# Latent attention's value product taken through the latents, in a hybrid decoder layer on eight cores

## The chip, the cores and the metric

One Trainium2 chip, all 8 of its cores (die 0: cores 0 to 3, die 1: cores 4 to 7). The metric is device time in microseconds of the slowest core, median of several runs. Each core computes 64 of the 256 tokens (core // 2) and, from the output projection on, half of the columns (core % 2). Nothing is exchanged between cores: what all tokens need, each core computes itself.

## The reference, cut to what matters

```python
proj = xn @ w_in                       # 2048 -> latents, NSA q, k, v, gates
cq  = rmsnorm(cq, mla_q_lat_g)
q   = (cq @ mla_w_uq).reshape(B, T, 16, 192)          # rank 512
ckv = rmsnorm(ckv, mla_kv_lat_g)                      # (1, 256, 512)
k_nope = (ckv @ mla_w_uk).reshape(B, T, 16, 128)
v      = (ckv @ mla_w_uv).reshape(B, T, 16, 128)
k = concatenate([k_nope, broadcast(kr)])
q = apply_rope(rmsnorm(q, g), ...); k = apply_rope(rmsnorm(k, g), ...)
o_mla = dense_causal_attention(q, k, v, 192 ** -0.5)  # softmax(q k^T) v
y_mla = o_mla @ w_proj_mla
# NSA branches (compressed, selected, window) -> y_nsa
h = x + (sig(g_mla) * y_mla + sig(g_nsa) * y_nsa) @ w_out
out = h + SwiGLU(rmsnorm(h))
```

All data is float32. Sixteen heads are treated as eight pairs.

## The kernel before

Every weight goes once from HBM through the core, in the order in which TensorE uses it: 620 units of at most 1024 columns on 128 partitions (512 KB), a unit being a few 128-row chunks of one weight tile. `schedule()` writes this list (`phase0`, `phase1`, `phase2`, then the rest), and beside it the steps that hang on a unit with a delay in units (`sc.add`, `sc.fill`, `sc.empty`). `Schedule.finish` sorts both by position and gives each engine its own sequence; `build()` walks it. SyncE (SP) only issues the loads, in order (L904).

Where a load may land is decided by `places`: it takes the piece of buffer that was freed first, and SP waits for the `used` signal of the unit that held it. The buffers are `sc.rooms`: 8 units of ring (`raw`), 2 units (`more_raw_116`), 6 units in `more_raw_117`, of which 3 open when the x input is done and 3 after the last scores; and late ones: `more_raw_118` (4 units, open when pair 7's values are made), `more_raw_119` and `whi_raw` (7 units together, open when `mla_uk_last` is used). As the loads are issued in order, one that waits holds all behind it.

Products of the x projection for all tokens and of `ckv` are made of split operands (`SPLIT`, L1605 to L1607): ScalarE rounds the weights to float32r (`whi`, L916), VectorE takes the rest (`wlo`, L1162), and three matmuls with 256 or 512 moving columns replace one. All other products are plain float32 (`x` 64 or 60 columns stationary, weights moving, L1615).

- Phase 0 (to about 335 us): the combined projection. The tiles for keys and values of all tokens alternate with those for the core's own queries and gates. The kv latents are scaled in `lat_kv` and turned into `ckvT_hi` and `ckvT_lo`.
- Phase 1 (the pair stage, about 338 to 495 us): ten slots. Slot p loads and multiplies for pair p the key weights (`uk`, 1 unit, 24 matmuls of 128x256), the value weights (`uv`, the same), the query weights (`uq`, 2 units, plain) and 5 units of the block compression (`fk`, `fv`, plain). Between them stand the turns of pair p-1's keys and queries (`turn_km` twice, `turn_q`), its scores (`S`, L1733), and for pair p-2 the turn of the probabilities (`turn_probs`) and the values (`OP`, L1770): 4 matmuls, `v_m` stationary, 64 columns of `pT` moving. ScalarE empties `uk` into `km` and takes the squares (L927); VectorE empties `uv` into `v_m` (`done_uv`, L1263); GpSimd makes the key norms (L1452, L1519) and the query step `q_norm` (L1539 to L1548): mean square plus eps, rotation, reciprocal root, its negative, then the signal `q_ready`, for which `turn_q` waits (L1716 in the function for TensorE).
- Phase 2 (from about 495 us): `w_proj_mla` (`om`) with the NSA attention between its units, `w_proj_nsa`, `w_out`, and the SwiGLU weights with 1024 KB a load. TensorE needs less time here than the loads do.

Loads, signals and buffers that the prediction speaks of:

```python
[(3 * UNIT, (jobs[-1]["scores"], "scored")), (3 * UNIT, *x_done)],              # more_raw_117
[(4 * UNIT, (jobs[PAIRS - 1]["values"], "valued")), (3 * UNIT, (w2v.last, "used"))],  # more_raw_118
[(2 * UNIT, (mla_uk_last, "used")), (2 * UNIT, (cmp_v, "free_dve"))],           # more_raw_119
[(HI_COLS, (mla_uk_last, "used"))],                                             # whi_raw
```

`mla_uk_last` was set to `uv.last`, the last unit that needs split weights.

## Time and profile before

| what | value |
|---|---|
| median of 3 runs | 985.55 us (984.62 to 1035.88) |
| the profiled execution | 984.66 us |
| its span, on the slowest core (7) | 982.3 us |
| spans of the other cores | 964.3 to 977.9 us |
| busy share of PE, PEld, DVE, ACT, POOL | 86%, 45%, 28%, 25%, 10% |
| HBM read | 313.11 MB, 319 GB/s over the span |
| share of the 16 DMA engines | 96.1% for the weights' queue |

The profiled execution took 984.66 us, 2.4 us more than the span between its first and last instruction. PE is TensorE with its matmuls, PEld its weight loads (they overlap), DVE VectorE, ACT ScalarE, POOL GpSimd. The granted clock is TensorE's, as a share of 2.4 GHz. A timeline's duration of one matmul overlaps the next: what a row of matmuls costs is read from the distance of the starts. A float32 matmul has two records where its two halves are recorded (x8 for 4 matmuls), a transpose has one.

### The profile page before, as it was taken

The page shows a single profiled execution, that of the slowest core. Times are in us where ns is not written, and L with a number is a line of the kernel's source. Part 1 is how long each engine was busy: PE and PEld are TensorE (multiplying, and loading weights), DVE is VectorE, ACT ScalarE, POOL GpSimd, SP SyncE. Part 2 cuts the span into 40 slices and gives each one's busy share as a digit, 9 for nine tenths or more (in the row PEclk, how much of TensorE's full clock was granted, in tenths as well). Part 3 has the DMA queues.
Part 4 walks back from the last instruction along what each step waited for, and adds up shares of the span by engine and source line. Part 5 has one row for each costly group of instructions (what it writes and reads, how often), then busy time and mean ns, then how long its engine had stood idle before and what let it go on. Part 6 is the DMA issues. An engine that isn't in the chain of part 4 may idle for free.

```text
span 982.3 us, 10958 instructions; the slowest of 8 cores (964.3 to 982.3 us)
## 1 busy us (share of the span) xinstructions
PE 840.5 (86%) x4186; PEld 445.2 (45%) x4186; DVE 272.9 (28%) x548; ACT 248.4 (25%) x531; POOL 95.6 (10%) x186
## 2 busy tenths in 40 slices
PE   8999999999999999999999999766666666666665
PEld 5666677766666557678445543211111111111211
DVE  5334543343233343463433321111111111111000
ACT  6423333334233433433223321110000000000000
POOL 2100021511000423232100000000000000000000
PEclk9999999999999988888899999999999999999999
DMA  9999999999999998886999999999999999999997
GB/s 269 300 308 330 322 314 282 310 332 332 326 342 327 333 328 265 260 265 229 299 339 320 332 335 348 328 338 351 346 330 347 343 337 341 345 347 334 342 347 268
DMA packets 73662, 314.09 MB, mean 320 GB/s; under 512 B 8335, under 2 KB 8591, under 8 KB 57547
## 3 DMA queue, kind: packets, MB, share of 16 engines
q1 hardware_dynamic: 73531, 312.88, 96.1%
q10 hardware_dynamic: 80, 0.52, 0.2%
q8 instruction: 33, 0.54, 0.2%
q14 instruction: 18, 0.15, 0.0%
HBM read 313.11 MB, written 0.26 MB: 319 GB/s over the span
## 4 chain that ended last, share of the span: by engine, by line
PE 51%; DMA 43%; issue 2%; ACT 2%; DVE 1%; SPq 1%; POOLq 0%; POOL 0%; DVEq 0%; ACTq 0%
DMA more_raw<-w_half 23%; PE ps L1615 22%; DMA whi_raw<-w_half 10%; PE ps L1605 7%; PE ps L1607 6%; PE ps L1606 6%; DMA raw<-w_half 3%; PE ps L1733 3%; DMA more_raw<-w_shared 3%; PE ps L1587 3%; DMA raw<-w_shared 2%; PE ps L1770 2%; DMA x_raw<-xT 2%; ACT whi L916 1%; SPq L904 0%
## 5 line engine op out<-in xcount | busy, mean ns | idle before, releaser
L1615 PE MATMUL ps<-more_raw,hS 128*64 128x512 f32 x448 | 111.4, 620 | 56.2 <-DMA more_raw<-w_half 56.2
L1605 PE MATMUL ps<-whi,xT_hi 128*128 128x384 f32 (+2 forms) x320 | 120.6, 377 | 6.9 <-DVE wlo L1162 4.2
L1607 PE MATMUL ps<-whi,xT_lo 128*128 128x384 f32 (+2 forms) x320 | 116.6, 364 | 0.0
L916 ACT ACTIVATE tmp<-ps 64x512 f32<-64x512 f32 (+2 forms) x71 | 33.4, 470 | 291.1 <-PE ps L1615 288.9
L1162 DVE TENSOR_TENSOR wlo<-raw,whi 128x1024 fp32r<-128x1024 f32 (+2 forms) x64 | 71.7, 1125 | 80.7 <-ACT whi L916 80.5
L1615 PEld LDWEIGHTS ps<-more_raw,hS 128*64 128x64 f32 x448 | 29.2, 139 | 133.2 <-DMA more_raw<-w_half 72.8
L916 ACT ACTIVATE whi<-raw 128x1024 fp32r<-128x1024 f32 (+2 forms) x64 | 62.1, 973 | 81.6 <-DMA raw<-w_shared 79.3
L1606 PE MATMUL ps<-wlo,xT_hi 128*128 128x512 f32 (+2 forms) x212 | 78.2, 369 | 0.0
L1605 PEld LDWEIGHTS ps<-whi,xT_hi 128*128 128x128 f32 x320 | 60.4, 189 | 38.5 <-issue 25.7
L1615 PE MATMUL ps<-raw,xS 128*64 128x512 f32 (+2 forms) x344 | 74.6, 552 | 0.0
L1607 PEld LDWEIGHTS ps<-whi,xT_lo 128*128 128x128 f32 x320 | 60.4, 189 | 6.5
L1615 PE MATMUL ps<-raw,hS 128*64 128x512 f32 x144 | 34.9, 604 | 22.7 <-DMA raw<-w_half 22.7
L1162 DVE TENSOR_TENSOR more_wlo<-more_raw,whi 128x768 fp32r<-128x768 f32 (+2 forms) x32 | 34.0, 1068 | 60.4 <-ACT whi L916 60.2
L916 ACT ACTIVATE whi<-more_raw 128x768 fp32r<-128x768 f32 (+2 forms) x32 | 29.7, 935 | 62.8 <-DMA more_raw<-w_shared 62.6
L1615 PE MATMUL ps<-more_raw,xS 128*64 128x512 f32 (+2 forms) x200 | 45.3, 557 | 0.0
L1606 PEld LDWEIGHTS ps<-wlo,xT_hi 128*128 128x128 f32 x212 | 40.3, 190 | 4.5
L1605 PE MATMUL ps<-whi,ckvT_hi 128*128 128x256 f32 x128 | 40.4, 316 | 0.7 <-DVE wlo L1162 0.7
L1424 DVE TENSOR_TENSOR ff_g<-ps,tmp 64x512 f32<-64x512 f32 x11 | 7.5, 683 | 118.7 <-ACT tmp L916 118.7
L1615 PE MATMUL ps<-whi_raw,hS 128*64 128x512 f32 x112 | 27.1, 604 | 14.0 <-DMA whi_raw<-w_half 14.0
L1607 PE MATMUL ps<-whi,ckvT_lo 128*128 128x256 f32 x128 | 39.0, 304 | 0.0
L1615 PEld LDWEIGHTS ps<-raw,xS 128*64 128x64 f32 x344 | 22.6, 136 | 35.7 <-issue 35.6
L1606 PE MATMUL ps<-more_wlo,xT_hi 128*128 128x384 f32 (+2 forms) x108 | 38.3, 354 | 0.0
(261 smaller groups left out, 1062.1 us busy)
## 6 DMA issues: line engine op xcount, KB each, us to landing
more_raw<-w_half SPq DMA_DIRECT2D x80, 1024.0 KB, 32.9
raw<-w_shared SPq DMA_DIRECT2D x130, 512.0 KB, 11.6
more_raw<-w_shared SPq DMA_DIRECT2D x91, 512.0 KB, 12.8
raw<-w_half SPq DMA_DIRECT2D x27, 1024.0 KB, 33.4
raw<-w_shared SPq DMA_DIRECT2D x66, 384.0 KB, 10.6
whi_raw<-w_half SPq DMA_DIRECT2D x18, 1024.0 KB, 33.3
more_raw<-w_shared SPq DMA_DIRECT2D x46, 384.0 KB, 10.7
whi_raw<-w_shared SPq DMA_DIRECT2D x15, 512.0 KB, 18.3
```

The source lines that it names most:

```text
L916: return nc.scalar.activation(dst, src, ACT.Copy, **kw)
L1162: nc.vector.tensor_tensor(raw_of(u, wlo), raw_of(u, raw), hi_of(u).bitcast(F32), ALU.subtract).then_inc(sem["lo"], 1)
L1424: nc.vector.tensor_tensor(ff_g[:, s["n"] % 2, :], ps[s["tile"].banks[0]][TOP, :], tmp[TOP, s["tmp"], :], ALU.add).then_inc(sem["free_dve"], 1)
L1587: return nc.tensor.transpose(dst, src, ident[0:rows, 0:rows])
L1605: nc.tensor.matmul(dst, x_hi, w_hi, start=first and not (shared and t), stop=False, skip_group_check=shared)
L1606: nc.tensor.matmul(dst, x_hi, w_lo, start=False, stop=False, skip_group_check=shared)
L1607: ins = nc.tensor.matmul(dst, x_lo, w_hi, start=False, stop=last, skip_group_check=shared)
L1615: ins = nc.tensor.matmul(dst, x, w_hi, start=c0 + c < 2, stop=c0 + c >= tile.chunks - 2, skip_group_check=True)
L1733: return nc.tensor.matmul(dst, l, r, skip_group_check=True, **kw)
L1770: return nc.tensor.matmul(dst, l, r, skip_group_check=True, **kw)
```

## The change

Values are no longer made for all tokens from the latents. For each pair the probabilities are first multiplied with the scaled latents (`latent`: 8 matmuls, 128x128 of `lat_kv` stationary, 128 columns of `pT` moving, into all 512 columns of bank 5), ScalarE copies the result to `utS` (128x512), and then the value weights are applied to it, unsplit (8 matmuls, the weights 128x128 stationary, 64 columns of `utS` moving). The value weights of pair p are now loaded in slot p+2 and pass neither ScalarE nor VectorE; the copy into `v_m` is gone. `lat_kv` must live through phase 1 and moves to 64 KB, `vc_in` moves to 44 KB, so that one of the three early units of `more_raw_117` opens only when `vc_in` has been turned. `mla_uk_last` is now `uk.last`. The second `turn_km` and `turn_q` move behind the key weights. GpSimd rotates the queries first and signals `q_roped`, for which `turn_q` waits; `q_ready` is waited for by VectorE before it forms the negative maximum of the scores.

```diff
-    nsa_q_norm = sc.add(t.last, 3, Step("q_norm", ("q_ready",), which="nsa", p=None, of=t.done))
+    nsa_q_norm = sc.add(t.last, 3, Step("q_norm", ("q_roped", "q_ready"), which="nsa", p=None, of=t.done))
...
+        if which == "mla":
+            job["latent"] = Step("latent", ("gathered", "ut_out"), job=job)
+            job["values"] = Step("values", ("o_free",), job=job)
+            job["read"] = (job["latent"], "gathered")
...
-            uv = Tile("ckv", [("mla_w_uv", 2 * p * DV, 2 * DV)], RANK // P, 4, odd)
...
+        if two:
+            sc.add(phase1[-1], 0, two["job"]["latent"])
+            for c in range(RANK // P):
+                sc.made[f"ut{two['p']}", c] = (two["job"]["latent"], "ut_out")
+        if one:
+            one["turn_k"].append(sc.fill(phase1[-1], 0, "turn_km", "dve", pair=one, h=1))
+            one["turn_q"] = sc.fill(phase1[-1], 0, "turn_q", "act", which="mla", p=one["p"], of=one["q_norm"], old=jobs[-1] if jobs else None)
...
         if two:
-            sc.add(phase1[-1], 0, two["job"]["values"], act=D_O)
+            uv = Tile(f"ut{two['p']}", [("mla_w_uv", 2 * two["p"] * DV, 2 * DV)], RANK // P, 4, ())
             phase1 += uv.units
-            pr["done_uv"] = sc.empty(uv, "done_uv", "dve", pair=pr)
+            two["uv"] = two["job"]["values"].about["uv"] = uv
+            sc.add(uv.last, 0, two["job"]["values"], act=D_O)
...
-    mla_uk_last = uv.last
+    mla_uk_last = uk.last
...
-        [(3 * UNIT, (jobs[-1]["scores"], "scored")), (3 * UNIT, *x_done)],
-        [(4 * UNIT, (jobs[PAIRS - 1]["values"], "valued")), (3 * UNIT, (w2v.last, "used"))],
+        [(3 * UNIT, (jobs[-1]["scores"], "scored")), (UNIT, *[(t, "filled") for t in vc_turns]), (2 * UNIT, *x_done)],
+        [(4 * UNIT, (jobs[PAIRS - 1]["values"], "o_free")), (3 * UNIT, (w2v.last, "used"))],
...
-        lat_kv = over("lat_kv", [P, TT, RANK], F32, 32)
+        lat_kv = over("lat_kv", [P, TT, RANK], F32, 64)
...
-        vc_in = over("vc_in", [P, TT, GROUPS * DV], F32, 64)
+        vc_in = over("vc_in", [P, TT, GROUPS * DV], F32, 44)
...
+                elif k == "latent":
+                    job = s["job"]
+                    act.wait_ge(sem["gathered"], s.past(s, "gathered"))
+                    if job["before"]:
+
+                        act.wait_ge(sem["used"], s.past(job["before"]["values"]["uv"].last, "used"))
+                    copy(utS[:], UT.rearrange("p (c n) -> p c n", c=RANK // P)).then_inc(sem["ut_out"], 1)
...
-                    nc.vector.tensor_copy(v_m[:, pr["p"] % 2, :, :, :], b).then_inc(sem["free_dve"], 1)
...
+                    dve.wait_ge(sem["q_ready"], s.past(s["q"]["of"], "q_ready"))
                     nc.vector.tensor_scalar(nm[:, 0:n], mx[:, 0:n], LOWEST, neg_rq[:, w, p:p + 1], ALU.max, ALU.mult).then_inc(sem["negmax"], 1)
...
+                        rotate(rot_mla, Q_m[:, MLA_NOPE:MLA_NOPE + hw], Q_m[:, MLA_NOPE + hw:DK], [rot_m[:, n, :] for n in range(4)],
+                               lambda c: c, lambda r_: r_[:, 0:hw]).then_inc(sem["q_roped"], 1)
                         nc.gpsimd.tensor_tensor(m, m, eps[:, 0:1], ALU.add)
...
+                    elif lhs.startswith("ut"):
+                        for j in range(2):
+                            ins = nc.tensor.matmul(OPS["mla"][:, j * OWN:(j + 1) * OWN], w_hi[:, j * DV:(j + 1) * DV], utS[:, c0 + c, j * OWN:(j + 1) * OWN],
+                                                   start=first and j == 0, stop=last and j == 1, skip_group_check=True)
...
-                    pe.wait_ge(sem["q_ready"], s.past(s["of"], "q_ready"))
+                    pe.wait_ge(sem["q_roped"], s.past(s["of"], "q_roped"))
...
+                elif k == "latent":
+                    pe.wait_ge(sem["pt_out"], s.past(s["job"]["turn"], "pt_out"))
+                    for c in range(RANK // P):
+                        for t in range(TT):
+                            ins = nc.tensor.matmul(UT[:, c * P:(c + 1) * P], lat_kv[:, t, c * P:(c + 1) * P], pT[:, t * P:(t + 1) * P],
+                                                   start=t == 0, stop=t == TT - 1, skip_group_check=True)
+                    ins.then_inc(sem["gathered"], 1)
```

TensorE, one slot of the pair stage, before, from the end of `uk` on (`Q_m` is the turn of the queries, `v_m` the values of the pair before the last; the three split products L1605 to L1607 stand eight times):

```order
L1607 MATMUL ps<-whi,ckvT_lo 128x256
L1587 MATMUL ps<-tables,Q_m 96x128 x2
L1770 MATMUL ps<-pT,v_m 128x64 x4
L1605 MATMUL ps<-whi,ckvT_hi 128x256
L1606 MATMUL ps<-wlo,ckvT_hi 128x256
```

And now, from the end of `uk` on, up to the scores (`lat_kv` is the new product with the latents, `utS` with the value weights in a buffer of raw weights; `km` the turn of the second head's keys):

```order
L1622 MATMUL ps<-whi,ckvT_lo 128x256
L1788 MATMUL ps<-pT,lat_kv 128x128 x8
L1602 MATMUL ps<-tables,km 96x128 x4
L1602 MATMUL ps<-tables,Q_m 96x128 x2
L1625 MATMUL ps<-utS,more_raw_117 128x64 x8
L1752 MATMUL ps<-masks 64x256 x2
L1752 MATMUL ps<-kT_m,qT 64x256 x4
```

The 24 split products of `uv` and the 4 of `v_m` are gone from the slot; 16 plain products stand in their place, the last 8 behind four and two transposes.

TensorE in the last slot of the pair stage, now (`hT` are the compression's second weights, `fv` its value blocks):

```order
L1602 MATMUL ps<-tables,probs 128x128 x2
L1629 MATMUL ps<-raw,hT 60x192 x3
L1788 MATMUL ps<-pT,lat_kv 128x128 x8
L1629 MATMUL ps<-more_raw_117,hT 60x192 x3
L1625 MATMUL ps<-utS,whi_raw 128x64 x8
L1634 MATMUL ps<-whi_raw,fv 60x512 x4
```

Before, that slot had only the four values products, behind both `hT` groups; now value weights are used there.

The DMA queue (SP) where the late buffers open, before (`more_raw_119` and `whi_raw` are those buffers; the first row waits for pair 7's value weights to be used):

```order
L904 DMA more_raw_119<-w_shared 128x1024 [waits used]
L904 DMA more_raw_119<-w_shared 128x1024
L904 DMA more_raw_116<-w_shared 128x576
L904 DMA raw<-w_shared 128x576
L904 DMA whi_raw<-w_shared 128x1024 x5
```

And now (the first row waits for pair 7's key weights to be used):

```order
L913 DMA more_raw_119<-w_shared 128x1024 [waits used]
L913 DMA more_raw_119<-w_shared 128x1024
L913 DMA whi_raw<-w_shared 128x1024 x2
L913 DMA raw<-w_shared 128x576
L913 DMA more_raw_117<-w_shared 128x576
L913 DMA whi_raw<-w_shared 128x1024 x3
```

The first of these loads is number 292 of the 495 before and number 289 now; the load that waits for pair 7's value weights to be used is now number 313. In phase 0, from unit 159 on, a load is allowed when TensorE has used the unit that lies 10 to 11 units of weights ahead of it before, and 8 to 9 now (counted from `places` in both kernels).

## Rows read from the trace of the kernel before

**Rows 1.** The page, part 2: TensorE's granted clock and DMA share in 40 slices

```profile
PEclk9999999999999988888899999999999999999999
DMA  9999999999999998886999999999999999999997
```

**Rows 2.** The view of all cores: span, mean granted clock

```profile
core 3: 970.8 us, clock 0.993
...
core 6: 977.9 us, clock 0.966
core 7: 982.3 us, clock 0.962
```

**Rows 3.** Windows, core 7: length, busy us of five engines (instructions); clock, DMA share, GB/s

```profile
100.00:180.00 80.00, 80.00 (x425) 57.30 (x424) 34.79 (x71) 30.26 (x59) 12.75 (x17) 1.00 0.96 302
180.00:335.00 155.00, 151.51 (x745) 96.55 (x745) 49.94 (x66) 53.23 (x90) 29.05 (x41) 1.00 1.00 331
335.00:375.00 40.00, 37.94 (x227) 25.57 (x224) 16.37 (x34) 15.50 (x38) 10.55 (x27) 0.82 1.01 330
375.00:466.00 91.00, 91.00 (x609) 66.80 (x610) 40.17 (x98) 35.73 (x108) 28.20 (x68) 0.81 0.79 250
500.00:965.00 465.00, 344.57 (x1564) 119.48 (x1564) 73.69 (x160) 62.98 (x162) 0.55 (x1) 0.99 1.00 340
```

**Rows 4.** Timeline of PE, core 7, one slot: start us, us, instructions

```profile
378.41 1.23 PE L1733 MATMUL ps<-kT_m,qT 96*64 96x256 f32 x8
...
386.40 0.73 PE L1587 MATMUL ps<-tables,km 128*96 128x128 f32 x4
...
387.65 0.40 PE L1605 MATMUL ps<-whi,ckvT_hi 128*128 128x256 f32 x1
...
391.21 1.18 PE L1770 MATMUL ps<-pT,v_m 128*128 128x64 f32 x8
392.19 0.40 PE L1605 MATMUL ps<-whi,ckvT_hi 128*128 128x256 f32 x1
...
395.58 0.32 PE L1733 MATMUL ps<-masks 128*64 128x256 bf16 x2
395.73 1.23 PE L1733 MATMUL ps<-kT_m,qT 96*64 96x256 f32 x8
```

**Rows 5.** The same view on core 4, at full clock: values of one NSA pair

```profile
519.16 1.05 PE L1770 MATMUL ps<-pT,v_n 128*128 128x128 f32 x8
520.15 0.48 PE L1770 MATMUL ps<-pT,v_c 60*128 60x128 f32 x2
```

**Rows 6.** Groups by line and form, core 7, 360 to 480 us

```profile
L1162 DVE TENSOR_TENSOR wlo<-raw,whi 128x1024 fp32r<-128x1024 f32 x8 | 9.8, 1220 | 1.9 <-ACT whi L916 1.9
...
L916 ACT ACTIVATE km<-ps 128x512 f32<-128x512 f32 x6 | 3.6, 600 | 0.5
```

**Rows 7.** Waits of PE on core 7, 340 to 495 us: total, times, longest

```profile
PE ps L1587 <- POOL neg_rq L1548: 1.3, 1, 1.3
```

**Rows 8.** Timeline of ACT, core 7: first split of the pair stage

```profile
335.54 1.06 ACT L916 ACTIVATE whi<-raw 128x1024 fp32r<-128x1024 f32 x1 [4.60 <-DMA raw<-w_shared]
```

**Rows 9.** Timeline of PE, core 7: start of pair 1's key weights

```profile
352.56 0.40 PE L1605 MATMUL ps<-whi,ckvT_hi 128*128 128x256 f32 x1
```

**Rows 10.** Timeline of PE, core 7: end of pair 7's key weights

```profile
460.80 0.43 PE L1587 MATMUL ps<-tables,Q_m 128*96 128x128 f32 x2
```

**Rows 11.** Timeline of the DMA queue (SPq), core 7: where the buffers open

```profile
461.00 0.33 SPq L904 DMA_DIRECT2D raw<-w_shared  x1
465.54 2.69 SPq L904 DMA_DIRECT2D more_raw<-w_shared  x4
```

**Rows 12.** Window of 2 us, core 7: the DMA's restart

```profile
466.00:468.00 2.00, 2.00 (x16) 0.98 (x14) 1.29 (x5) 0.39 (x1) 0.71 (x2) 0.81 0.23 27
```

**Rows 13.** Timeline of PE, core 7: values of pair 7

```profile
487.48 1.28 PE L1770 MATMUL ps<-pT,v_m 128*128 128x64 f32 x8
488.69 5.48 PE L1615 MATMUL ps<-whi_raw,fv 128*60 128x512 f32 x20
```

84 lines of the change are left out of this document (36 added, 48 removed).

## The prediction

> **What bounds the kernel now.** I read the page first, then all cores, windows by stage, the timelines of TensorE and of the DMA queue inside the pair stage, and last the waits. The page shows DMA at 0.9 or more in every slice but one, and the granted clock down in five slices in the middle [rows 1]. The time is that of core 7; core 6 is 4.4 us shorter and core 3, the next, 11.5 us [rows 2]. The windows say which resource paces which stage [rows 3]. From 500 us on DMA is at 1.00 and TensorE busy for 345 of 465 us: the weights' stream bounds it. From 180 to 335 us DMA is at 1.00 too, with TensorE at 151.5 of 155 us. Only in two stretches does the stream stand still: 100 to 180 us (0.96 of 80, 3 us idle) and 375 to 466 us (0.79 of 91, 19 us idle), both with TensorE busy throughout and full buffers. So the time is the stream's bytes plus the stream's idle, and an edit counts only by what it does to the idle: by when TensorE frees buffers, and by how far the queue has come then. On core 7 the pair stage runs at 0.81 of the 2.4 GHz level, which is why this core ends last.
>
> One chunk of 512 KB (0.524 MB) takes 0.524/331 = 1.58 us [rows 3]. The slot pitch is 395.73 - 378.41 = 17.32 us [rows 4].
>
> **The change part by part, on core 7.**
>
> TensorE, work of one pair. Removed: the value weights' 24 split products, 395.58 - 392.19 = 3.39 us, and the 4 products with `v_m`, 392.19 - 391.21 = 0.98 us [rows 4]; together 4.37 us. Added: 8 products with 64 moving columns and 128x128 float32 weights, the form of `v_m`: 8 x 0.98/4 = 1.96 us. And 8 with 128 moving columns, which stand only in NSA's values, at full clock: (520.15 - 519.16)/4 = 0.25 us [rows 5]. At the pair stage's clock I bound one by 0.25 (no effect of the clock) and 0.25/0.81 = 0.31 and take 0.29, so 2.3 us. Added: 4.3 us, net about 0, between -0.4 and +0.1. Eighteen products fewer in count, but plain ones, cost as much as the split ones did.
>
> Here the rows and a rule part. The row is that a plain product with 64 columns takes 0.245 us and one with 128 takes 0.25 at a higher clock [rows 4, 5]: the 128x128 weights cost as much as the columns. The Trainium skill (FP8 and Floating Point Precision, TensorE Precision Notes) states that true float32 makes four passes through the array. By passes alone the removed work is 24x256 + 4x4x64 = 7168 columns and the added 8x4x128 + 8x4x64 = 6144, so the pair would be one seventh cheaper, 0.6 us of 4.37. I go by the rows; the rule is a rival below.
>
> TensorE, a new wait. The value weights' products wait for ScalarE's copy of the gathered 128x512. The copy of that size takes 0.60 us [rows 6]; with a hand-over either way that the trace does not show alone (between 0.1 and 0.3 us each) it is 0.8 to 1.2 us. In front stand six transposes: ten take 387.65 - 386.40 = 1.25 us [rows 4], six 0.75. The wait is thus 0.05 to 0.45; I take 0.2 us in a pair. Behind it wait the scores and all else of the slot. In the last slot only one `hT` group stands there, and I take 0.7 for that pair. If ScalarE were late, up to 0.9 a pair.
>
> Waits that go. The queries' turn waited once, 1.3 us, for GpSimd's last step [rows 7]. The new signal comes before three of GpSimd's steps (the addition of eps, the root, the negative), not behind them, and I take the 1.3 us as gone. `q_ready` is now needed by VectorE after the scores, several us later: nothing. ScalarE loses eight roundings and gains eight copies; VectorE loses eight subtractions of 1.22 us [rows 6] and eight copies. Both engines are under half busy and wait for TensorE [rows 3]: nothing. The key norms start 2.3 + 0.5 us later in the slot, behind the new product and `km`'s second turn; they are needed only at the next slot's first turn, eight TensorE units on: nothing.
>
> Phase 0, less buffer. In the stretch with full buffers the stream is 10 to 11 chunks ahead before and 8 to 9 now, two chunks less. TensorE's position does not change there, since it is busy throughout; the stream stands 2 x 1.58 = 3.2 us further back when it becomes the bound. The first split of the pair stage waits for its load before, landing 335.54 [rows 8]; now 338.7. Bounds 1.6 and 3.2, I take 3.2.
>
> First slots. Pairs 0 and 1 now have no value weights in their slots. Pair 1's key weights are 7.5 chunks behind pair 0's, 11.9 us, so they land at 350.6, and are split and start at 353.0, against 352.56 [rows 9]. From there to pair 2's keys it took, before, to 387.65 - 17.32 = 370.3, 17.8 us; now 17.8 - 3.39 - 1.3 = 13.1, so 366.1: TensorE is 4.2 us ahead. Five more slots with the new wait cost 5 x 0.2 = 1.0. Pair 7's key weights ended at 460.80 [rows 10]; `km`'s second turn, 0.5 us, no longer stands before them: 460.8 - 4.2 + 1.0 - 0.5 = 457.1.
>
> Where the late buffers open. Before, the queue stood from 461.0 to 465.54, the end of pair 7's value weights, then issued at once [rows 11]. Now the opening hangs on the key weights: 457.1, which is 8.4 us earlier. But the queue is then at load 289 and not 292, three value-weight chunks further back, 4.8 us. Net -3.6 us.
>
> A new hold later. Load 313 now waits for pair 7's value weights, the last of the stage. From 460.80 to the end of `v_m`'s products at 488.69 [rows 10, 13] TensorE had 27.9 us, in which 3.39 + 3 x 0.98 = 6.3 us fall away and 0.5 + 3 x 4.3 + 3 x 0.2 + 0.7 = 14.7 come in: 457.1 + 27.9 - 6.3 + 14.7 = 493.4. The stream, started at 457.1 with the same delay of about 1.5 us as before (0.23 busy in the first two us [rows 12]), has carried the 22.6 chunks up to 313 at 494.4. A load issued at 493.4 starts at 495: some 1 us idle, between 0 and 5; I take +1.5.
>
> Sum: -3.6 + 1.5 = -2.1 us; the phase-0 loss is in the first term. The profiled execution took 984.66, the median of the runs is 985.55, 0.9 above it: 984.66 - 2.1 + 0.9 = 983.5, and I say 984. Cores at full clock have less idle to give and the same loss in phase 0; they stay below core 7 as long as its clock is lower. Two per cent, about what a measurement can tell from no change here, is 19.7 us.
>
> **The rivals.**
>
> The clock stays up on cores 6 and 7. Their pair stage ran at 0.81, that of the others at 1.00, and nothing in the rows says why those two. The new stage has other products. Then core 3's kind sets the time: 970.8 + 2.4 + 0.9 = 974, with the edits' own -2 to +2. For it: only two of eight cores are lowered. Against: the stage stays dense, TensorE busy 91 of 91 us. 974.
>
> The new wait is exposed (slower). ScalarE takes `utS` only after what stands before it; if the products with the value weights wait 1.2 us in each pair and not 0.2, the stage loses 8 us, the opening comes 5 us later and load 313 all 8. From 0.45 us a pair on the change loses. Then 983.5 + 8 = 991.5. For it: six transposes are short cover. Against: ScalarE is busy for 36 of 91 us of the stage [rows 3], and loses a rounding of a chunk in each slot.
>
> The passes count (the rule above). 0.6 us a pair is 0.6 x 5 = 3 us by the opening and the hold at 313 is gone: 983.5 - 4.5 = 979. Against: the 64-column row.
>
> The lower clock reaches other stages. If 50 us of phase 0 ran at 0.81, TensorE would need 50 x 0.23 = 12 us more before the stream can go on: 996, and more if it lasts. For it: such drops exist here; against: TensorE was busy 151 of 155 us there at 1.00.
>
> **How the numbers follow.** Forecast (no change to speak of, 979 to 990): 0.62. Clock stays up: 0.12. New wait exposed: 0.12. Passes: 0.08. Clock lower elsewhere: 0.06. The range goes from 972 (the first rival with its gain) to 995 (the second with its upper end); outside lies part of the first and most of the last. Faster by over 2% (below 966) needs the clock rival and more gain than the edits can give: 0.04. Slower by over 2% (above 1005): a long drop of the clock, 0.04. Within 2%: 0.92.
>
> **What would show it.** Right: in the pair stage a slot of about 17.5 us on core 7, its product groups at 2.3 and 2.0 us, a wait for `utS` of some tenths before the second; the first load into `more_raw_119` near 457; DMA below 1.00 near 495; landing of the first split near 338.7; no wait for GpSimd. Wrong: core 7 at clock 1.00 in the stage, or another core last; a slot under 17 us, which would make the weights' cost in plain products smaller than I read it; DMA share in 100 to 180 us unchanged, which would mean that the lost buffers cost nothing.

## The result: 989.88 us against 985.55, and the profile after

The changed kernel takes 989.88 us (median of 11 runs, 987.28 to 998.15), the kernel before 985.55 (11 runs, 983.15 to 1035.88). The ratio is 1.0055, 95% interval 1.0037 to 1.0072: half a per cent slower, where I forecast 984, a little faster. It is far below the 2% that I had set as the bound, and the sign is what has to be explained. In many executions of either kernel one or more pairs of cores run a part of the program at a lower clock and end some 15 us later than the others; the ratios here and below leave out the executions that this lengthens most.

Five of the eight cores of the changed kernel (span, mean granted clock):

```profile
core 1: 971.6 us, clock 0.991
...
core 3: 985.5 us, clock 0.989
...
core 5: 982.9 us, clock 0.987
core 6: 977.0 us, clock 0.990
core 7: 980.9 us, clock 0.991
```

Nothing is left of the picture of [rows 2]: no pair of cores has a lowered clock, and core 3 ends last at full clock. The page says the same in its row of clocks and DMA shares, which stands for [rows 1]:

```profile
PEclk9999999999999989999999999999999999999999
DMA  9999999999999999999999999999999999999995
```

Windows of core 3, the same stretches as in [rows 3] (length, busy time of five engines; clock, DMA share, GB/s):

```profile
100.00:180.00 80.00, 80.00 (x426) 57.53 (x424) 35.41 (x76) 30.39 (x58) 10.37 (x17) 1.00 0.96 294
180.00:335.00 155.00, 148.35 (x722) 96.45 (x718) 49.15 (x65) 52.50 (x90) 20.84 (x36) 0.99 1.00 319
335.00:375.00 40.00, 33.00 (x178) 18.00 (x175) 11.73 (x27) 12.57 (x34) 14.67 (x23) 0.91 0.99 319
375.00:466.00 91.00, 90.57 (x698) 65.33 (x696) 40.51 (x114) 37.39 (x119) 30.12 (x87) 1.00 0.97 307
500.00:965.00 465.00, 334.14 (x1530) 115.61 (x1529) 72.72 (x158) 62.36 (x160) 0.55 (x1) 1.00 1.00 336
```

The stage of pairs carries 307 GB/s and not 250. Most of that is the clock: the six cores of the kernel before that were at full clock carried 299 there on average. The share in 100 to 180 us is unchanged at 0.96, though fewer GB/s are carried, 294 against 302. And TensorE is busy for 3 us less between 180 and 335 us, and for 5 us less of the 40 behind it, at a clock of 0.91 (0.82 before). One slot of the pair stage, TensorE on core 3, for [rows 4] (start, duration):

```profile
378.26 1.95 PE L1788 MATMUL ps<-pT,lat_kv 128*128 128x128 f32 x16
380.05 0.60 PE L1602 MATMUL ps<-tables,km 128*96 128x128 f32 x4
380.48 0.38 PE L1602 MATMUL ps<-tables,Q_m 128*96 128x128 f32 x2
380.90 2.00 PE L1625 MATMUL ps<-utS,raw 128*128 128x64 f32 x16
382.83 0.30 PE L1752 MATMUL ps<-masks 128*64 128x256 bf16 x2
```

The product with the latents takes 380.05 - 378.26 = 1.79 us, the one with the value weights 382.83 - 380.90 = 1.93, together 3.72 us at full clock. The six transposes between them take 0.85 us; ScalarE's copy of `utS` (at 380.25, 0.60 us) is nearly hidden by them. The landing of the first split of the stage, for [rows 8], and TensorE's waits between 340 and 495 us, for [rows 7] (total, times, longest):

```profile
344.90 1.06 ACT L925 ACTIVATE whi<-more_raw 128x1024 fp32r<-128x1024 f32 x1 [5.72 <-DMA more_raw<-w_shared]
```

```profile
PE ps L1602 <- issue: 3.6, 1, 3.6
PE ps L1620 <- DVE more_wlo L1182: 2.0, 1, 2.0
PE ps L1602 <- ACT kT_n L925: 1.3, 1, 1.3
```

GpSimd is gone from the waits, and a wait of 3.6 us that I had not forecast has come in, at the turn of pair 0's keys. `issue` means that the profile shows nothing that TensorE waited for there; what it was is seen in VectorE's rows below.

### The profile page after: what moved, and what is told of

Its sections match the earlier page's. It is cut to its first block, busy times and chain, and to the rows that moved or that the text cites. A ratio compares the mean times of both kernels' runs of the same rounds, so it can differ in the third digit from the quotient of the medians.

```text
span 985.5 us, 10927 instructions; the slowest of 8 cores (971.6 to 985.5 us)
## 1 busy us (share of the span) xinstructions
PE 821.0 (83%) x4186; PEld 435.4 (44%) x4186; DVE 261.0 (26%) x532; ACT 244.2 (25%) x531; POOL 85.7 (9%) x186
## 4 chain that ended last, share of the span: by engine, by line
PE 51%; DMA 44%; DVE 2%; issue 1%; ACT 1%; SPq 1%; DVEq 0%; POOL 0%; ACTq 0%
DMA more_raw<-w_half 27%; PE ps L1634 20%; PE ps L1620 7%; PE ps L1621 6%; PE ps L1622 6%; DMA raw<-w_half 6%; DMA raw<-w_shared 5%; DMA whi_raw<-w_half 3%; PE ps L1752 3%; PE ps L1602 3%; DMA more_raw<-w_shared 2%; PE ps L1625 2%; PE ps L1788 1%; PE ps L1796 1%; ACT whi L925 0%
## 5 line engine op out<-in xcount | busy, mean ns | idle before, releaser
L1634 PE MATMUL ps<-more_raw,hS 128*64 128x512 f32 x488 | 119.5, 611 | 68.3 <-DMA more_raw<-w_half 64.5
L1182 DVE TENSOR_TENSOR wlo<-raw,whi 128x1024 fp32r<-128x1024 f32 (+2 forms) x60 | 67.4, 1128 | 90.5 <-ACT whi L925 90.0
L1634 PE MATMUL ps<-raw,xS 128*64 128x512 f32 (+2 forms) x372 | 79.6, 555 | 0.0
L1182 DVE TENSOR_TENSOR more_wlo<-more_raw,whi 128x768 fp32r<-128x768 f32 (+1 forms) x28 | 29.0, 1035 | 70.4 <-ACT whi L925 70.4
L925 ACT ACTIVATE whi<-more_raw 128x768 fp32r<-128x768 f32 (+1 forms) x28 | 25.4, 906 | 79.9 <-DMA more_raw<-w_shared 79.8
L1634 PE MATMUL ps<-raw,hS 128*64 128x512 f32 x112 | 27.1, 604 | 18.0 <-DMA raw<-w_half 18.0
L1634 PE MATMUL ps<-more_raw,xS 128*64 128x512 f32 (+2 forms) x172 | 38.7, 550 | 0.0
L1443 DVE TENSOR_TENSOR tmp<-ps,tmp 64x512 f32<-64x512 f32 x11 | 7.5, 683 | 117.4 <-ACT tmp L925 117.4
L1634 PE MATMUL ps<-more_raw,fS 128*64 128x512 f32 x104 | 25.2, 603 | 13.2 <-DMA more_raw<-w_half 11.6
L1621 PE MATMUL ps<-more_wlo,xT_hi 128*128 128x384 f32 (+1 forms) x100 | 35.3, 353 | 0.0
```

Of the source, the lines that this page charges most:

```text
L925: return nc.scalar.activation(dst, src, ACT.Copy, **kw)
L1182: nc.vector.tensor_tensor(raw_of(u, wlo), raw_of(u, raw), hi_of(u).bitcast(F32), ALU.subtract).then_inc(sem["lo"], 1)
L1621: nc.tensor.matmul(dst, x_hi, w_lo, start=False, stop=False, skip_group_check=shared)
L1634: ins = nc.tensor.matmul(dst, x, w_hi, start=c0 + c < 2, stop=c0 + c >= tile.chunks - 2, skip_group_check=True)
```

## The experiments

How times are compared here: besides each run's median the table below gives two numbers that the lowered pairs do not touch: the mean span over the cores whose mean clock is above 0.975, with its standard error over the executions, and the median of the executions in which all eight cores are above it. The runs went to three chips, A, B and C, on which the same kernel differs by over 10 us; a difference is taken only on one chip. The changed kernel itself did not run on chip A.

| chip | kernel | median (runs), ratio to before | mean of full-clock cores | against before | all eight at full clock |
|---|---|---|---|---|---|
| A | before | 1000.28 (11) | 978.7 ± 0.6 | | 985.2 (2) |
| A | before, less early room | 1000.28 (6), 1.0044 [0.995, 1.0137] | 981.9 ± 0.7 | +3.2 | 990.9 (2) |
| A | changed, full early room | 998.30 (6), 0.9911 [0.9771, 1.0051] | 977.1 ± 0.7 | -1.6 | 983.7 (2) |
| A | changed, turn waits for `q_ready` | 1000.61 (5), 0.9955 [0.9819, 1.0091] | 982.0 ± 1.3 | +3.3 | 988.1 (2) |
| A | changed, keys scaled first | 989.93 (5), 0.9959 [0.9855, 1.0063] | 981.1 ± 0.6 | +2.4 | 988.3 (3) |
| B | before | 994.00 (29) | 971.5 ± 0.2 | | 977.3 (2) |
| B | changed | 994.77 (12), 0.997 [0.9886, 1.0055] | 973.7 ± 0.3 | +2.2 | 980.3 (4) |
| B | before, three units late | 1001.75 (12), 1.004 [0.9955, 1.0125] | 981.7 ± 0.4 | +10.2 | 986.4 (4) |
| B | changed, late opening | 997.88 (13), 1.004 [0.9942, 1.0138] | 974.6 ± 0.4 | +3.1 | 981.8 (1) |
| C | before, with the next three | 986.77 (24) | 967.9 ± 0.1 | | 973.8 (10) |
| C | changed, `lat_q` turned later | 974.64 (12), 1.0005 [0.9988, 1.0021] | 968.5 ± 0.4 | +0.6 | 974.2 (9) |
| C | before, `lat_q` turned later | 988.10 (6), 1.0153 [1.0113, 1.0192] | 968.2 ± 0.5 | +0.3 | none |
| C | changed, both waits out | 986.98 (14), 1.0018 [0.9958, 1.0077] | 967.6 ± 0.4 | -0.3 | 972.8 (4) |
| C | before, with the next three | 987.27 (27) | 968.1 ± 0.2 | | 974.0 (7) |
| C | changed | 976.69 (11), 0.9966 [0.9909, 1.0024] | 969.8 ± 0.5 | +1.7 | 975.4 (7) |
| C | before, less room, `lat_q` later | 986.48 (13), 0.9989 [0.9913, 1.0064] | 968.9 ± 0.4 | +0.8 | 974.2 (5) |
| C | before, less early room | 977.09 (11), 0.9972 [0.9917, 1.0026] | 970.0 ± 0.4 | +1.9 | 975.9 (7) |

The ratios' intervals are a per cent and more wide where lowered pairs fall into them, too wide for what is asked here; the 1.0153 is that of six executions that all had a lowered pair. The reading goes by the last three columns.

### The parts of the change, one at a time (chip A)

In these texts "lead" is how far the loads are ahead of TensorE, in units or chunks of 512 KB. The kernel before with the change's early room alone:

```diff
+    vc_turns = turns
...
-        [(3 * UNIT, (jobs[-1]["scores"], "scored")), (3 * UNIT, *x_done)],
+        [(3 * UNIT, (jobs[-1]["scores"], "scored")), (UNIT, *[(t, "filled") for t in vc_turns]), (2 * UNIT, *x_done)],
...
-        lat_kv = over("lat_kv", [P, TT, RANK], F32, 32)
+        lat_kv = over("lat_kv", [P, TT, RANK], F32, 64)
...
-        vc_in = over("vc_in", [P, TT, GROUPS * DV], F32, 64)
+        vc_in = over("vc_in", [P, TT, GROUPS * DV], F32, 44)
```

> The kernel before, with one part of the change alone: the kv latents at 64 KB and the compression's value input at 44 KB, so that one of the three early units of more_raw_117 opens only when that input has been turned. Theory A (the lost early buffer is what slows the projection stage): every core's first split of the pair stage starts 6 to 10 us later than in the kernel before (about 335.5), the lost time is still there at the end, and the kernel is 6 to 12 us slower. Theory B (it costs what I predicted, two chunks of lead): 3 us later, 3 us slower. Theory C (the slower stream of the projection stage in the changed kernel comes from the chip's memory, not from this kernel's buffers): same as before within 2 us, GB/s from 180 to 330 us at 331.

Measured +3.2 ± 0.9 us, Theory B's size. The changed kernel with the room of before, the gathering product reading `v_n`:

```diff
-        [(3 * UNIT, (jobs[-1]["scores"], "scored")), (UNIT, *[(t, "filled") for t in vc_turns]), (2 * UNIT, *x_done)],
+        [(3 * UNIT, (jobs[-1]["scores"], "scored")), (3 * UNIT, *x_done)],
...
-        lat_kv = over("lat_kv", [P, TT, RANK], F32, 64)
+        lat_kv = over("lat_kv", [P, TT, RANK], F32, 32)
...
-        vc_in = over("vc_in", [P, TT, GROUPS * DV], F32, 44)
+        vc_in = over("vc_in", [P, TT, GROUPS * DV], F32, 64)
...
-                            ins = nc.tensor.matmul(UT[:, c * P:(c + 1) * P], lat_kv[:, t, c * P:(c + 1) * P], pT[:, t * P:(t + 1) * P],
+                            ins = nc.tensor.matmul(UT[:, c * P:(c + 1) * P], v_n[:, t, 0, c * P:(c + 1) * P], pT[:, t * P:(t + 1) * P],
```

> The changed kernel with the early buffer of before: three early units, the kv latents at 32 KB, where they die with the projection stage; the product with the probabilities takes the window branch's values in their place (same shape, same place in the order), so the latent attention's result is not the reference's. Theory A: the first split of the pair stage returns to about 335.5 and the kernel is 6 to 10 us faster than the changed one, below the kernel before. Theory B: 3 us faster than the changed one. Theory C: no difference to the changed kernel. If the clock of cores 6 and 7 in the pair stage stays at 1.00 here too, its rise belongs to the new products and not to the later start; if it falls to 0.81, it belongs to the start.

Measured -1.6 ± 0.9 us. The first split of the pair stage lands at 340.2 us on average over the cores at full clock, and at 343.1 in the run before it: 2.9 us for the room, again Theory B's size. So the change is a sum of two parts of opposite sign: the room that it takes for `lat_kv` costs about 3 us on this chip, and what it does in the pair stage seems to give 1 to 2 us back, a gain that is less than twice its error.

Two small parts. The queries' turn waiting for `q_ready` again:

```diff
-                    pe.wait_ge(sem["q_roped"], s.past(s["of"], "q_roped"))
+                    pe.wait_ge(sem["q_ready"], s.past(s["of"], "q_ready"))
```

> The changed kernel with the queries' turn waiting for q_ready again, GpSimd's steps left in their new order. If the earlier signal was worth something, TensorE waits for GpSimd before a queries' turn in some slots, 1 to 4 us in all, and the kernel is up to 2 us slower. If the new place of the turn (behind the new product) had already covered it, no wait and no difference.

And VectorE scaling pair 0's keys ahead of the next split, not behind it:

```diff
-            pr["k_norm"] = sc.add(uk.last, UK_LATER, Step("mla_k_norm", ("k_rstd", "k_scaled", "k_roped"), pair=pr, shared=shared_key), dve=1)
+            pr["k_norm"] = sc.add(uk.last, UK_LATER, Step("mla_k_norm", ("k_rstd", "k_scaled", "k_roped"), pair=pr, shared=shared_key), dve=int(p > 0))
```

> The changed kernel with VectorE scaling pair 0's keys ahead of the split of pair 1's key weights, not behind it. Theory D (TensorE's wait of 3.6 us before the first keys' turn, and the low clock behind it, is a queueing behind a split that waits for its load): that wait goes, TensorE waits instead at pair 1's key weights for about 1 us, and stands 3 to 5 us further in the stage. Whether the end moves: if the stream is already the bound there, by under 2 us; if TensorE is, by 3 to 5 us faster.

The two lie within 0.9 us of each other and of the kernel before with less room. With the queries' turn waiting for `q_ready` again, six of the eight cores show no wait for GpSimd between 340 and 495 us and two show 0.5 us (3 to 5 us on most cores of the kernel before): the new place of the turn, behind the product with the latents, covers nearly all of it, and the earlier signal is worth little beside that. The second goes for the 3.6 us wait. In the changed kernel ScalarE, VectorE and TensorE, core 3, do this:

```profile
357.12 1.06 ACT L925 ACTIVATE whi<-raw 128x1024 fp32r<-128x1024 f32 x1 [4.97 <-DMA raw<-w_shared]
...
358.21 1.23 DVE L1182 TENSOR_TENSOR wlo<-raw,whi 128x1024 fp32r<-128x1024 f32 x1 [10.10 <-ACT whi L925]
359.35 1.13 DVE L1272 SCALAR_TENSOR_TENSOR km<-km,rs_k,g_head 128x128 f32<-128x128 f32 x4
...
360.58 1.06 PE L1602 MATMUL ps<-tables,km 128*96 128x128 f32 x4 [3.63 <-issue]
```

The scaling of pair 0's keys stands behind a subtraction that waits for ScalarE's rounding, which waits for a load; TensorE turns the keys right behind it. With the scaling ahead of it, core 0 of that run shows

```profile
363.53 0.36 PE L1620 MATMUL ps<-whi,ckvT_hi 128*128 128x256 f32 x1 [2.03 <-DVE wlo L1182]
...
376.88 0.61 PE L1602 MATMUL ps<-tables,km 128*96 128x128 f32 x4 [2.14 <-issue]
```

```profile
335.00:375.00 40.00, 33.92 (x194) 16.63 (x192) 11.19 (x21) 14.30 (x37) 17.69 (x25) 1.00 0.98 317
```

The wait before pair 0's keys is gone; TensorE waits 2.0 us at pair 1's split key weights in its place, and 2.1 us a slot later. The clock in that stretch is 0.96 to 1.00 over the eight cores, where the first profile of the changed kernel has 0.91 to 0.96. What this is worth in time chip A can't tell, as the changed kernel did not run beside it; on chip C the same edit on top of another (below) gives 0.9 ± 0.5 us. The DMA share says why it is little: it is 0.98 to 1.00 there in both kernels, so the weights' stream is the bound, and TensorE's idle beside it costs nothing at once.

### How much a unit of early room is worth, and the opening (chip B)

The changed kernel itself, for a comparison on one chip:

> The changed kernel itself, beside the kernel before on one chip. Theory A (the early room that was given up costs more than the late buffers that open sooner give back): over the cores at full clock 981.5 us on average against 978.7 of before, ratio 1.003 to 1.006, profiled execution 987 to 990. Rival B (the two kernels were timed on different chips or at different times, and the kernel itself is level): cores at full clock 978 to 980, ratio 0.999 to 1.001.

All three early units held back in the kernel before, in place of one:

```diff
-        [(3 * UNIT, (jobs[-1]["scores"], "scored")), (UNIT, *[(t, "filled") for t in vc_turns]), (2 * UNIT, *x_done)],
+        [(3 * UNIT, (jobs[-1]["scores"], "scored")), (3 * UNIT, *[(t, "filled") for t in vc_turns])],
```

`vc_turns` and the places of `lat_kv` and `vc_in` are as in the first of these experiments.

> The kernel before with all three units of the early room held back until the compressed values are turned, where the first layout experiment held back one. Theory A (each chunk of lead that is lost is time in which the weights' stream stands, some 1.6 us): two chunks more than in the first layout experiment, so 981.9 + 3.2 = 985 us over the cores at full clock, ratio about 1.0065 to before, and the first split landing 3 us later than there. Rival B (the stream caught up from the other buffers, and the loss of the first layout experiment was the moved tensors, not the lead): 982 again, ratio 1.003.

The changed kernel, late buffers opened later:

```diff
-    mla_uk_last = uk.last
+    mla_uk_last = uq.last
```

> The changed kernel with the late buffers (whi_raw and half of the last room) opened by the last pair's query product where the change opens them by its key product, some 8 us later, about where the kernel before opened them. Theory A (the sooner opening is worth what my sum gave it, 3.6 us with its three chunks): cores at full clock 985, ratio to before 1.0065. Rival B (on a core at full clock the stream has only some 7 us of idle there, and the opening is worth 1 to 2 us): 982.5 to 983.5, ratio 1.004 to 1.005. Rival C (worth nothing, as the buffers of the ring cover it): 981.5.

And the kernel before for its profile, no edit:

> The kernel before, for a profile of it on this chip. Theory A (the quick stream of the first profile, 331 GB/s between 180 and 330 us, was that execution's, since the changed kernel with the full room back had 319 to 326): 318 to 326 GB/s there, first split product of the pairs at 342 to 346 us, not 338, and 983 to 986 us if no pair of cores is at a lower clock; a wait for GpSimd's neg_rq of 1 us or more is seen at the query turns. Rival B (the profile of before is typical): 331 GB/s, 338 us.

Measured: the change +2.2 us (Theory A: 2.8; Rival B falls). Three units late +10.2 us, 3.4 a unit, 7.0 more than one unit cost on chip A (and 8.3 more than on chip C, where one unit cost 1.9): more than either theory gave. The late opening 0.9 us above the changed kernel, just below Rival B's 1 to 2 us. The kernel before has all eight cores at full clock in its profile, 976.23 us; its stream, 326 and 328 GB/s in 180 to 335 us on cores 0 and 3, lies between the two theories, and its first split lands at 333 to 339 us, on B's side: this chip is a quicker one than A.

The four profiles give an account of where the stream loses and gains. MB carried in each stretch (the GB/s of the windows times their length), mean over the cores at full clock:

```
                            to 100  100-180  180-340  340-375  375-466  466-500  by 500
before (8 cores)             30.17    24.42    52.48    11.58    27.08    11.47  157.20
changed (8)                  29.99    23.87    51.72    11.66    28.28    11.26  156.78
before, three late (6)       29.34    23.80    49.92    11.54    28.09    11.34  154.03
changed, late opening (6)    29.98    23.91    51.23    11.61    27.59    11.31  155.62
```

After 500 us all four carry the same 338 GB/s to the end, so a MB missing by then is 3.0 us. The changed kernel is 0.18 + 0.55 + 0.76 = 1.49 MB behind by 340 us, 4.4 us; it makes up 0.08 MB by 375 us and 1.20 MB or 3.6 us from 375 to 466 us; then it loses 0.21, 0.6 us. The sum is 0.42 MB or 1.2 us, beside 1.0 us between the two profiles' mean spans (971.5 and 972.5); over all executions the difference is 2.2 us, of which this account of one profile each explains about half. With three units late the deficit by 500 us is 3.17 MB or 9.4 us, beside 9.8 us of span (981.3). How far one profile can be trusted is seen in the last row: up to its opening it is the same program as the changed kernel, and it carries 51.23 MB from 180 to 340 us against 51.72, 0.49 MB or 1.5 us less.

The opening itself, the DMA queue on core 0 of before and of changed on this chip:

```profile
452.98 2.67 SPq L904 DMA_DIRECT2D more_raw<-w_shared  x4
...
456.34 3.02 SPq L904 DMA_DIRECT2D whi_raw<-w_shared  x5
```

```profile
446.53 0.91 SPq L913 DMA_DIRECT2D more_raw<-w_shared  x2
447.48 1.07 SPq L913 DMA_DIRECT2D whi_raw<-w_shared  x2
```

6.45 us sooner on this core. Over the eight cores the opening lies at 451.5 us on average before and at 447.3 in the changed kernel, 4.2 us sooner, between 13.6 us sooner and 4.3 us later on single cores. Holding it back costs 28.28 - 27.59 = 0.69 MB in that stretch, 2.1 us, of which 0.9 ± 0.5 is seen in the timed cores. The rest of the 1.20 MB is not the opening's. The kernel before with three units late has no sooner opening and makes up 1.01 MB in that stretch (28.09 against 27.08): a stream that stands behind full buffers makes up an earlier loss by standing less.

### Where the early loss arises

The loss between 180 and 340 us was a surprise: the DMA share there is 1.00 in [rows 3]. These are windows around 215 us, first core 4 of the kernel before (chip B), then core 6 of the changed kernel, then core 3 of the run with three units late:

```profile
210.00:215.00 5.00, 5.00 (x30) 4.21 (x28) 1.92 (x2) 1.29 (x3) 0.00 (x0) 1.00 1.01 335
215.00:220.00 5.00, 5.00 (x26) 3.62 (x27) 1.57 (x2) 2.01 (x3) 0.00 (x0) 1.00 0.97 335
220.00:240.00 20.00, 20.00 (x102) 12.32 (x102) 7.07 (x11) 8.12 (x18) 4.02 (x8) 1.00 1.00 323
```

```profile
210.00:215.00 5.00, 1.16 (x10) 0.59 (x8) 3.40 (x6) 0.92 (x2) 1.21 (x1) 0.85 1.03 353
215.00:220.00 5.00, 5.00 (x14) 3.39 (x15) 1.92 (x2) 1.96 (x3) 0.00 (x0) 0.50 0.93 285
220.00:240.00 20.00, 20.00 (x102) 13.40 (x102) 6.17 (x9) 7.13 (x16) 4.65 (x8) 0.99 0.88 279
```

```profile
215.00:220.00 5.00, 4.43 (x14) 2.73 (x15) 2.34 (x3) 1.96 (x3) 0.00 (x0) 0.53 1.04 401
220.00:240.00 20.00, 20.00 (x100) 14.41 (x100) 4.39 (x8) 6.28 (x15) 3.40 (x8) 0.95 0.72 228
```

To read in this order: TensorE stands still for 3.84 us (1.16 busy of 5), then its clock is at 0.50 of full for 5 us, the lower of its two levels, so that it falls some 6 us behind; then, in 220 to 240 us, the stream stands (0.88, with less room 0.72), as I read it because the buffers that TensorE should have freed are still full. What TensorE waits for is the turn of the queries' latents:

```profile
214.32 0.66 PE L1602 MATMUL ps<-tables,lat_q 64*128 64x64 f32 x4 [3.84 <-DVE lat_q L1240]
```

VectorE on that core, changed kernel:

```profile
203.88 0.73 DVE L1301 SCALAR_TENSOR_TENSOR lat_q<-ps,rx,tmp 64x512 f32<-64x512 f32 x1
210.11 0.96 DVE L1182 TENSOR_TENSOR more_wlo<-more_raw,whi 128x768 fp32r<-128x768 f32 x1 [5.49 <-ACT whi L925]
211.20 0.68 DVE L1185 CUSTOM_DVE_ANT_0 dve_junk<-lat_q 64x512 bf16<-64x512 f32 x1
...
213.43 0.74 DVE L1240 SCALAR_TENSOR_TENSOR lat_q<-lat_q,rs_lat,g_lat 64x512 f32<-64x512 f32 x1 [0.45 <-POOL rs_lat L1464]
```

`lat_q` is there at 204.6, but its squares stand behind a subtraction of weights, that behind ScalarE's rounding, and that behind a load, on which ScalarE waited for 6.76 us:

```profile
209.23 1.83 ACT L925 ACTIVATE whi<-more_raw 128x768 fp32r<-128x768 f32 x2 [6.76 <-DMA more_raw<-w_shared]
```

In the kernel before, core 4, the same load is awaited for 3.35 us, the subtraction starts 4.2 us behind `lat_q` and not 6.2, and TensorE stands for 0.33 us:

```profile
200.76 0.74 DVE L1290 SCALAR_TENSOR_TENSOR lat_q<-ps,rx,tmp 64x512 f32<-64x512 f32 x1 [1.40 <-ACT tmp L916]
204.96 0.96 DVE L1162 TENSOR_TENSOR wlo<-raw,whi 128x768 fp32r<-128x768 f32 x1 [3.46 <-ACT whi L916]
```

```profile
204.08 0.85 ACT L916 ACTIVATE whi<-raw 128x768 fp32r<-128x768 f32 x1 [3.35 <-DMA raw<-w_shared]
```

The kernel before can stand there too: over its eight cores the wait at `lat_q` is 0 to 3.1 us, mean 1.6, and on two of them the clock between 205 and 225 us is below 1.00. In the changed kernel on chip B it is 0.4 to 4.3 us, mean 2.6, with five cores of eight at a lowered clock; in the profile after it is 1.9 to 5.0, mean 3.4, seven of eight. Among the cores of one execution the wait goes with the span: on chip B core 5 of the changed kernel waits 0.4 us and ends at 964.5, core 6 waits 3.8 and ends at 979.1.

The test is to take the wait away and leave the room as it is: the turn of `lat_q` two units later, behind more products.

```diff
-    lat_turns.append(sc.fill(t.last, 7, "turn_lat_q", "act", [("cq", c) for c in range(RANK // P)], of=scaled))
+    lat_turns.append(sc.fill(t.last, 9, "turn_lat_q", "act", [("cq", c) for c in range(RANK // P)], of=scaled))
```

On the changed kernel:

> The changed kernel with the turn of lat_q two units later (behind one more split and one more plain group of products). In its profiles TensorE stood there 2.6 us on average over the cores (0.4 to 4.3), its clock was at 0.83 to 0.91 between 205 and 225 us on the cores with long waits, and the stream stood behind it at 220 to 240 us. Theory D (the chunk of lead that was given up makes loads land later for the splits, the splits stand ahead of lat_q in VectorE's order, TensorE idles, its clock falls, and with less lead the stream stands): no wait there, clock 1.00 in 205 to 225, some 0.7 MB more carried by 340 us, and the cores at full clock 2 us sooner, thus level with before or up to 1 us below it. Rival E (the pure lead term: a chunk of lead less costs 3.2 us wherever TensorE stands): the wait goes, but bytes by 340 us and the time stay as in the changed kernel, 2 us above before.

On the kernel before:

> The kernel before with the turn of lat_q two units later. There the wait was 1.6 us on average (0 to 3.1) and only two of eight cores fell to a clock of 0.91. Theory D: with one chunk of lead more the stream does not stand at 220 to 240 us, so little is to be had: 0 to 1 us sooner. Rival E: no difference.

On the changed kernel together with the keys scaled first:

> The changed kernel with both waits taken out that come from VectorE's order: the turn of lat_q two units later, and pair 0's keys scaled ahead of the next split. The second alone showed nothing on the time, as the stream runs at its full rate in that stretch. Theory D: as the run with the later turn alone, 0 to 0.5 us below it. A rival (with TensorE further ahead at 340 us the late buffers open sooner): 1 to 1.5 us below it.

Core 0 of the changed kernel with the later turn:

```profile
210.00:215.00 5.00, 5.00 (x28) 2.94 (x24) 3.19 (x6) 1.04 (x2) 1.21 (x1) 1.00 0.98 318
215.00:220.00 5.00, 5.00 (x27) 3.31 (x25) 1.92 (x2) 2.56 (x4) 0.00 (x0) 1.00 1.00 342
220.00:240.00 20.00, 20.00 (x106) 13.92 (x106) 6.73 (x10) 7.24 (x17) 3.99 (x8) 1.00 1.00 337
```

No wait at `lat_q` on any core, the clock 1.00 on all eight, and the stream runs through. The changed kernel is then 0.6 ± 0.4 us above before, where Theory D had it level or below, and 0.3 ± 0.4 below with both waits out; the 0.9 between these two lies between the 0.5 of Theory D and the 1 to 1.5 of its rival and decides nothing. On the kernel before the same edit does nothing (+0.3 ± 0.5), which fits either theory. As these ran on a third chip, three more kernels ran there:

> The changed kernel itself again, on one chip with the next two. Theory D (the loss is in the standing at lat_q and what follows it): cores at full clock 2 to 3 us above before on average, waits of 2 us or more at lat_q on most cores, none of them below 0.3. Rival B (level on this chip): within 0.5 us of before.

> The kernel before with the smaller early room (the first layout experiment) and the turn of lat_q two units later. Theory D: the smaller room costs 1 us or less once TensorE does not stand at lat_q; cores at full clock within 1 us of before, clock 1.00 in 205 to 225 us. Rival E (pure lead): 3 us above before, like the same kernel with the turn at its old place.

> The kernel before with the smaller early room alone, once more beside the others. Both theories: 3 us above before over the cores at full clock, as measured on the first chip (3.2); wait at lat_q 2.5 to 4.5 us, clock at 0.83 to 0.91 in 205 to 225 us on most cores.

The changed kernel +1.7 us, and +0.6 with the later turn; the kernel before with less room +1.9 us, and +0.8 with the later turn. Twice 1.1 us goes with the standing at `lat_q`, each with an error of some 0.6, so that neither is clear by itself and their mean, 1.1 ± 0.4, is; 0.6 to 0.8 us stays, each with an error of 0.4. Rival E, which had all of the loss stay, falls on the two together, and Theory D has the right sign and half of the size. The bytes by 340 us agree in part: 105.53 MB in the changed kernel, 106.43 with the later turn, 107.70 in the kernel before with the later turn. They don't in the kernel before with less room, 106.38 against 106.37, where the waits in that one profile were short (0.6 to 2.8 us on the cores at full clock). The loss of 3 us that I expected of less room was that of chip A; here it is 1.9.

## Why the prediction was wrong

**Whose time it is.** The first step that failed: "The time is that of core 7." In the profiled execution core 7 ended at 982.3 us with its pair stage at 0.81 of the clock [rows 2, 3], and its 984.66 stood beside the median of 985.55, which I took to confirm it. The prediction saw that cores at full clock "have less idle to give and the same loss in phase 0", and set them aside. The six cores at full clock in that profile ended at 964.3 to 970.8, 968.0 on average, the level of chip C, where executions with all eight cores at full clock take 974 us. The executions of before near 984 us are at the level of chip A, where such executions take 985. It looks as if the two numbers met by chance, a lowered pair in one and a slower stream in the other; the cores' spans of those executions are not at hand, so this stays an inference. The stream of the last half, the same program in both kernels and DMA at 1.00, speaks for it. First core 3 of the kernel before, then core 3 of the changed one, in the two first profiles:

```profile
500.00:960.00 460.00, 329.98 (x1487) 110.22 (x1483) 67.26 (x138) 56.88 (x141) 0.55 (x1) 0.99 1.00 338
```

```profile
500.00:960.00 460.00, 330.27 (x1514) 114.64 (x1513) 72.72 (x158) 62.36 (x160) 0.55 (x1) 1.00 1.00 336
```

Over the cores at full clock it is 338.3 and 335.9 GB/s; the profiles of chips B and C lie at 338 to 339 and those of chip A at 335 to 336. So the two first profiles look like profiles of different chips; then part of what differs between them, 331 and 319 GB/s in 180 to 335 us among it, is not the change's. What is shown: once no pair is lowered, the stage of pairs has not 19 us of idle to give but 5 to 9. Core 0 of before on chip B, where the eight cores have DMA shares of 0.90 to 0.94:

```profile
375.00:466.00 91.00, 88.98 (x683) 63.50 (x683) 47.09 (x120) 39.01 (x118) 32.06 (x78) 1.00 0.94 299
```

On core 7 the loss of phase 0 disappeared in a stream that stood anyway. On a core at full clock most of it stays. The first rival's condition, that the clock stays up, came true in the profile after and its 974 did not: core 3 ended at 985.5 us on what looks like the slower chip, and on chip C such executions of the changed kernel take 975.4.

**Phase 0, the size and the place.** The second: "TensorE's position does not change there, since it is busy throughout; the stream stands 2 x 1.58 = 3.2 us further back." By bytes it is 4.4 us by 340 us on chip B, and TensorE's position does change. It loses its place at 211 us, in a stretch that I passed over because its DMA share was 1.00 and TensorE busy for 151.5 of 155 us [rows 3]. The 3.5 us missing there were the sign: 1.9 of them are the wait at `lat_q` on core 7 (its clock stayed at 1.00 behind it; on cores 0 and 3 of the same profile, with 1.8 and 1.9 us, it was 0.91 in 205 to 225 us). The sum took one loss in 100 to 180 us (measured 1.6 us of the 4.4) and none in 180 to 340 (2.3). I weighed what else might fall to a lower clock, and named a drop in phase 0 as a rival, but as an accident of a core and not as something that the change brings about.

**The opening and its gain.** The third: "Net -3.6 us." The opening was to come 8.4 us sooner on a core at 0.81, which is 6.8 at full clock; measured 4.2 on average on chip B, 6.45 on core 0. The -3.6 was the stream's place behind the opening, with the loss of phase 0 in it. By bytes the changed kernel is still 0.21 MB or 0.6 us behind the kernel before by 466 us. That it makes up 1.20 MB or 3.6 us from 375 us on is the same figure by chance: 0.69 MB of it is the opening, and the kernel before with less room alone, which has no sooner opening, makes up 0.49 MB in the same stretch on chip C (27.77 against 27.28 MB in the kernel before with the later turn). The hold at load 313: 1.5 us estimated; 0.21 MB or 0.6 us in 466 to 500 us. By bytes 4.4 - 3.6 + 0.6 - 0.2 (340 to 375 us) gives +1.2 and not -2.1.

**TensorE's work.** Net 0, and it is: from one pair's scores to the next (`kT_m,qT`) the starts lie 14.79 and 14.78 us apart in the kernel before on chip B, 14.74 and 14.78 in the changed one. By the rule of the four passes (the Trainium skill, FP8 and Floating Point Precision, TensorE Precision Notes), a rival of mine at 979, a slot would have been 0.5 us shorter at full clock, an estimate. The trace does not show that: at 0.22 us for 128 columns and 0.24 for 64 the moving columns don't set the time of these products.

**The new wait.** Tenths, as taken: TensorE's weight loads waited 2.0 us for `utS` in seven slots, 0.29 each. The slower rival by this wait falls.

**The wait for GpSimd.** It is gone, but not by the step that I gave, the signal that comes before three of GpSimd's steps: with the old signal it stays gone but for 0.5 us on two cores, and it is the turn's new place that covers it. In the kernel before it was more than the one of 1.3 us in [rows 7], on core 0 of chip B

```profile
PE ps L1587 <- POOL neg_rq L1548: 4.0, 3, 2.0
```

The time shows nothing of the signal either (982.0 ± 1.3 against 981.1 ± 0.6 of the other small edit on chip A).

**The key norms.** "Nothing" was wrong as a statement on waits (3.6 us and a clock of 0.91), and as one on the time it is off by little: 0.9 ± 0.5 us on chip C.

**The first split** lands at 344.90, not 338.7. About half of that is the chip: over the eight cores it lands at 334.1 and 342.8 us on average in the two first profiles, 8.7 us apart, and at 335.4 (333.0 to 338.8) and 339.3 (332.6 to 344.7) in the two of chip B, 3.9 us apart, where my term was 3.2. The sign that I had named for lost buffers that cost nothing, an unchanged DMA share in 100 to 180 us, hardly tells: it is 0.96 on core 7 of the first profile and on core 3 of the second, and over the eight cores of chip B it falls by 0.01 while the bytes fall by 0.55 MB.

What is open: the size of the first pair of medians. They differ by 4.3 us, chip A gives 2.4 to 3.3 for kernels close to the changed one, chips B and C 2.2 and 1.7; if the two ran on different chips, the 4.3 is not the change's alone. The waits at `lat_q` are longer where the stream is slower (4.2 us on average in both small edits on chip A, 2.6 on B), which fits, but the later turn was not tried on chip A. Nor is it separated what the remaining 0.6 to 0.8 us are, nor whether the room costs more on chip A (3.2 ± 0.9) than on chip C (1.9 ± 0.4).

No version beats the kernel before beyond the error. The nearest is the changed kernel with both waits out, 0.3 us below it with an error of 0.4.

## What to carry to other kernels

Judge a buffer that is given up by every place at which it was lead: where TensorE stops for something else, the stream runs on by its lead alone, and a load that comes later can lengthen that stop through the in-order queues of the engines between. Before taking a profile's slowest core for the time, see whether its clock is the others', and redo the sum for a core at full clock; a term that vanishes in one core's idle may stay in another's. And count bytes carried by a few fixed times, over all cores: where the stream is the bound they say in which stretch time is lost, though one profile is trusted only to 1 or 2 us (0.49 MB between two executions of the same program here).

## What the runs showed of the hardware

- A stop of TensorE for 3 to 5 us at `lat_q` was mostly followed by a lowered clock (mean of 215 to 220 us 0.50 on core 6 of the changed kernel, 0.66 on core 3 in the profile after, 0.72 on core 0 of before, chip B); a stop below 1.8 us there was followed by it in none of these profiles. That the array's clock falls to 1.2 GHz when it idles is also in the Trainium skill (TensorE: Matmul & The Clock Gate, Part 1); the trace agrees, and the price on core 6 was 2.5 us behind a stop of 3.84.
- The other lowering, to 0.81 or so, takes neighbouring cores in pairs (6 and 7 in [rows 2]; in the executions of the experiments 227 such pairs and never one core of a pair alone; which pair it is changes from execution to execution, in either kernel), and it comes at different places: at 335 to 495 us there, in other runs before 180 us, where such cores carried 20 to 21 MB between 100 and 180 us and the others 24.
- The same kernel with all cores at full clock took 985 us on one chip, 977 on the second, 974 on the third.
